# Late scores of a stick-breaking attention kernel: two heads in the two halves of TensorE's rows

### What is the reference?

```python
proj = x @ w_in                      # q | k | v | gate, each 1024 wide
z = q @ k.T * HEAD_DIM ** -0.5       # per head
past = key_position < query_position
log_1mb = where(past, log_sigmoid(-z), 0)
rev_cs = cumsum(log_1mb, axis=-1, reverse=True)
w = where(past, exp(log_sigmoid(z) + rev_cs - log_1mb), 0)
o = w @ v
y = (o * silu(g)) @ w_out
out = layer_norm(ALPHA * x + y, ln_g, ln_b)
```

### What was edited?

The second half of K is kept as `k2_hi` and `k2_lo`, both over both heads, and q as `q_hi` and `q_lo` over both heads beside the diagonal one. The late scores of both heads are now one step of three products for each head; each contracts over the 64 partitions of its head, and the heads alternate, into two banks. Copies and subtractions for K's second half go over 128 partitions at once, and a clearing of `q_own` goes away. In the order of steps the two late scores stand together, a little later or earlier than before, and always behind other work after chunk 0 (a single one of these places is shown).

```diff
+    def late_z(p):
+        return [("z", p, 1), ("z", p, 2)]
...
-    steps += [("z", 2, 1), ("k", 3, (0, 0)), ("z", 2, 2), ("k", 3, (0, 1)), ("k_read", 3, 0),
+    steps += [("k", 3, (0, 0)), *late_z(2), ("k", 3, (0, 1)), ("k_read", 3, 0),
...
-    steps += [("values", 6, 0), ("values", 6, 1), ("z", 7, 1), ("z", 7, 2), ("o_read", 6, 0), ("o_read", 6, 1),
+    steps += [("values", 6, 0), ("values", 6, 1), *late_z(7), ("o_read", 6, 0), ("o_read", 6, 1),
...
 
         k_hi = sb("k_hi", [P, HALF], F32R)
         k_lo = sb("k_lo", [P, HALF], F32R)
-        k_both = sb("k_both", [P, 2, HALF], F32R)
+        k2_hi = sb("k2_hi", [P, HALF], F32R)
+        k2_lo = sb("k2_lo", [P, HALF], F32R)
 
 
         q_diag = sb("q_diag", [P, 2, P], F32R)
-        q_own = sb("q_own", [P, 2, 2, P], F32R)
+        q_hi = sb("q_hi", [P, P], F32R)
+        q_lo = sb("q_lo", [P, P], F32R)
         qg = sb("qg", [P, 4 * P])
         silu = sb("silu", [P, SILUS, ROWS])
         vv = sb("vv", [P, KT, 2 * V_PAIRS, 2 * HEAD], F32R)
...
 
         def k_parts(p, h):
 
-            return CHUNKS * p + (1, CHUNKS)[h]
+            return 2 * p + h + 1
 
         def hi_count(part, n, u):
 
...
                     mm = nc.tensor.transpose(ps[:, GB, i * P:(i + 1) * P], qg[:, i * P:(i + 1) * P], ident[:, :])
                 mm.then_inc(qg_turned, 1)
 
-            def scores(p, c):
-                n = CHUNKS * p + c
-                if c == 0:
-
-                    pe.wait_ge(qg_split, p + 1)
-
-                pe.wait_ge(k_split, n + 1)
+            def scores(p):
+                n = CHUNKS * p
+
+                pe.wait_ge(qg_split, p + 1)
+
+                pe.wait_ge(k_split, k_parts(p, 0))
                 if n >= len(ZB):
 
                     pe.wait_ge(sigmoids_done, n - len(ZB) + 1)
                 else:
 
                     pe.wait_ge(v_split, n + 1)
-                products = 3 if c == 0 else 2
-                for product in range(products):
-                    if c == 0:
-
-                        q = q_diag[:, (0, 0, 1)[product], :]
-                        k = (k_hi, k_lo, k_hi)[product][:, :]
-                    else:
-
-                        q = q_own[:, c - 1, product, :]
-                        k = k_both[:, c - 1, :]
-                    mm = nc.tensor.matmul(ps[:, ZB[n % 2], :], q, k, start=(product == 0),
-                                          stop=(product == products - 1))
+                for product in range(3):
+
+                    q = q_diag[:, (0, 0, 1)[product], :]
+                    k = (k_hi, k_lo, k_hi)[product][:, :]
+                    mm = nc.tensor.matmul(ps[:, ZB[n % 2], :], q, k, start=(product == 0), stop=(product == 2))
                 mm.then_inc(z_done, 1)
+
+            def late_scores(p):
+                n = CHUNKS * p + 1
+
+                pe.wait_ge(k_split, k_parts(p, 1))
+
+                pe.wait_ge(sigmoids_done, n)
+                if p == 0:
+
+                    pe.wait_ge(v_split, FIRST_TILES)
+                for product in range(3):
+                    for head in range(2):
+
+                        q = (q_hi, q_hi, q_lo)[product][mine(head), :]
+                        k = (k2_hi, k2_lo, k2_hi)[product][mine(head), :]
+                        mm = nc.tensor.matmul(ps[:, ZB[(n + head) % 2], :], q, k, start=(product == 0),
+                                              stop=(product == 2))
+                        if product == 2:
+                            mm.then_inc(z_done, 1)
 
             def turn(p, i):
 
...
                     project_first_v()
                 elif step == "turn_qg":
                     turn_qg(p)
-                elif step == "z":
-                    scores(p, i)
+                elif step == "z" and i == 0:
+                    scores(p)
+                elif step == "z" and i == 1:
+                    late_scores(p)
                 elif step == "turn_w":
                     turn(p, i)
                 elif step == "values":
...
 
                     act.wait_ge(z_done, CHUNKS * p if h else CHUNKS * (p - 1) + 1)
                 bank = (TB if p == 1 else PROJ)[h]
-                if h == 0:
-                    copy(k_hi[:, :], ps[:, bank, :]).then_inc(k_hi_done, 1)
-                else:
-                    for head in range(2):
-                        copy(k_both[mine(head), head, :], ps[mine(head), bank, :]).then_inc(k_hi_done, 1)
+                copy((k_hi, k2_hi)[h][:, :], ps[:, bank, :]).then_inc(k_hi_done, 1)
 
             def v_high(g, j):
 
...
                     act.wait_ge(qg_split, p)
                 else:
 
-                    act.wait_ge(cleared, 2)
+                    act.wait_ge(cleared, 1)
                 if p >= SILUS:
 
                     act.wait_ge(gated_parts, 2 * (p - SILUS + 1))
 
                 act.wait_ge(qg_turned, p + 1)
                 q, g = turned_qg(p)
+                copy(q_hi[:, :], q)
                 for head in range(2):
-                    src = q[mine(head), :]
-                    copy(q_diag[mine(head), 0, mine(head)], src[:, 0:LATE])
-                    copy(q_own[mine(head), head, 0, :], src)
-                    copy(q_own[mine(1 - head), head, 0, :], src)
+                    copy(q_diag[mine(head), 0, mine(head)], q[mine(head), 0:LATE])
                 nc.scalar.activation(silu[:, p % SILUS, :], g, ACT.Sigmoid).then_inc(q_hi_done, 1)
 
             def sigmoids(p, c):
...
 
             def k_low(p, h):
                 bank = (TB if p == 1 else PROJ)[h]
-                if h == 0:
-
-                    dve.wait_ge(k_hi_done, CHUNKS * p + 1)
-                    nc.vector.tensor_tensor(k_lo[:, :], ps[:, bank, :], k_hi[:, :].bitcast(F32),
-                                            ALU.subtract).then_inc(k_split, 1)
-                else:
-                    for head in range(2):
-
-                        dve.wait_ge(k_hi_done, CHUNKS * p + head + 2)
-                        hi, lo = k_both[mine(head), head, :], k_both[mine(1 - head), head, :]
-                        nc.vector.tensor_tensor(lo, ps[mine(head), bank, :], hi.bitcast(F32),
-                                                ALU.subtract).then_inc(k_split, 1)
+                hi, lo = ((k_hi, k_lo), (k2_hi, k2_lo))[h]
+
+                dve.wait_ge(k_hi_done, k_parts(p, h))
+                nc.vector.tensor_tensor(lo[:, :], ps[:, bank, :], hi[:, :].bitcast(F32), ALU.subtract).then_inc(k_split, 1)
 
             def q_low(p):
 
                 dve.wait_ge(q_hi_done, p + 1)
                 q, g = turned_qg(p)
                 for head in range(2):
-                    src, hi = q[mine(head), :], q_own[mine(head), head, 0, :].bitcast(F32)
-                    nc.vector.tensor_tensor(q_diag[mine(head), 1, mine(head)], src[:, 0:LATE], hi[:, 0:LATE],
-                                            ALU.subtract)
-                    nc.vector.tensor_tensor(q_own[mine(head), head, 1, :], src, hi, ALU.subtract)
+                    nc.vector.tensor_tensor(q_diag[mine(head), 1, mine(head)], q[mine(head), 0:LATE],
+                                            q_hi[mine(head), 0:LATE].bitcast(F32), ALU.subtract)
+                nc.vector.tensor_tensor(q_lo[:, :], q, q_hi[:, :].bitcast(F32), ALU.subtract)
                 nc.vector.tensor_tensor(silu[:, p % SILUS, :], g, silu[:, p % SILUS, :], ALU.mult).then_inc(qg_split, 1)
 
             def weights(p, c):
...
             nc.vector.memset(keep[:, :, 0:1], 0.0)
             nc.vector.memset(eps[:, :], EPS)
             nc.vector.memset(q_diag[:, :, :].bitcast(F32), 0.0).then_inc(cleared, 1)
-            nc.vector.memset(q_own[:, :, 1, :].bitcast(F32), 0.0).then_inc(cleared, 1)
             for h in HALVES:
                 cols = slice(h * HALF, (h + 1) * HALF)
 
...
             for n in range(1, KT):
                 x_low(n)
 
-            dve.wait_ge(cleared, 2)
+            dve.wait_ge(cleared, 1)
             for step, p, i in STEPS:
                 if step == "split_wo":
                     wo_low(p)
```

More of the change, by code:

```diff
@@ L124, in schedule @@
               *tile(0, 2), ("qg", 0, 2), ("qg", 0, 3), v_tile(0, 3)[0], ("turn_qg", 0, 0), ("q_read", 0, 0), *v_tile(0, 3)[1:],
[L125 to L128, removed]
+              ("v_read", 0, 3), ("z", 0, 0), ("turn_qg", 1, 0), *v_tile(0, 4)[:2], *late_z(0),
+              *v_tile(0, 4)[2:], ("k_read", 1, 0), ("v_read", 0, 4), ("k_read", 1, 1), ("q_read", 1, 0), *tile(0, 5),
+              *turn(0, 0, 1), ("z", 1, 0), *qg_splits(1, 0, 1), *v_tile(0, 6), *turn(0, 2), ("v_read", 0, 6),
+              *late_z(1), ("qg", 1, 0), ("qg", 1, 1), *v_tile(0, 7), *qg_splits(1, 2, 3), ("v_read", 0, 7), ("split_w", 1, (V_, 0))]
     steps += [("k", 2, (0, 0)), ("qg", 1, 2), ("qg", 1, 3), ("split_w", 1, (V_, 1)), *values(0), ("gate", 0, 0), *qg_splits(2, 0),
@@ L138, in schedule @@
               *values(2), ("gate", 2, 0), ("z", 3, 0)]
-    steps += [("qg", 2, 2), ("z", 3, 1), ("qg", 2, 3), ("z", 3, 2), ("split_w", 1, (V_, 2)), ("k", 4, (0, 0)),
```

(11 more changed lines are left out.)

### What does the profiler show before the change?

How to read it: one execution, slowest core, us unless ns; L and a number is a source line. 1 busy time by engine, 2 the same in 40 slices (tenths; PEclk the granted TensorE clock), 3 DMA queues, 4 the chain that set the end, 5 groups by cost and what they waited for, 6 DMA issues and landing times.

```text
span 266.2 us, 3384 instructions; the slowest of 8 cores (264.8 to 266.2 us)
## 1 busy us (share of the span) xinstructions
PE 257.2 (97%) x1246; PEld 214.3 (81%) x1246; DVE 172.2 (65%) x261; ACT 135.7 (51%) x254; POOL 29.0 (11%) x38
## 2 busy tenths in 40 slices
PE   8999999999999999999999999999999999999990
PEld 8777888888888888888888878888888888888870
DVE  0337496318799357987977495216473556999775
ACT  2555586134776267756846272306335446587430
POOL 0450000000000021410600400000000040600200
PEclk9999999999999999999999999999999999999997
DMA  4998995500006853500632107000703231506202
GB/s 64 286 327 219 315 315 166 175 0 1 1 2 158 118 169 109 158 0 2 191 89 62 56 0 217 23 0 21 176 0 81 79 89 68 161 6 172 98 2 79
DMA packets 9087, 28.32 MB, mean 106 GB/s; under 512 B 1008, under 2 KB 1904, under 8 KB 9072
## 3 DMA queue, kind: packets, MB, share of 16 engines
q1 hardware_dynamic: 9072, 28.12, 37.9%
HBM read 27.59 MB, written 0.52 MB: 106 GB/s over the span
## 4 chain that ended last, share of the span: by engine, by line
PE 91%; DMA 4%; DVE 2%; SPq 1%; ACT 0%; issue 0%; DVEq 0%
PE ps L519 31%; PE ps L578 29%; PE ps L615 8%; PE ps L696 5%; PE ps L655 5%; PE ps L595 4%; PE ps L671 4%; PE ps L711 4%; DMA x_raw<-in_xT 4%; SPq L457 1%; PE ps L629 1%; DVE y L1071 1%; DVE x_lo L926 0%; DVE y L1099 0%; ACT x_hi L752 0%; SPq L473 0%
## 5 line engine op out<-in xcount | busy, mean ns | idle before, releaser
L519 PE MATMUL ps<-x_hi,w_hi 128*128 128x512 f32 x112 | 43.8, 401 | 0.4 <-ACT x_hi L752 0.4
L578 PE MATMUL ps<-w_hi,x_hi 128*128 128x512 f32 x112 | 44.1, 394 | 0.0
L578 PE MATMUL ps<-w_hi,x_lo 128*128 128x512 f32 x112 | 43.7, 390 | 0.0
L578 PE MATMUL ps<-w_lo,x_hi 128*128 128x512 f32 x112 | 43.6, 389 | 0.0
L519 PE MATMUL ps<-x_lo,w_hi 128*128 128x512 f32 x112 | 42.7, 392 | 0.1
L519 PE MATMUL ps<-x_hi,w_lo 128*128 128x512 f32 x112 | 42.6, 391 | 0.0
L977 DVE TENSOR_TENSOR_SCAN keep<-keep,first 128x512 f32<-128x512 f32 (+1 forms) x24 | 30.3, 1261 | 5.3 <-ACT take L841 5.2
L752 ACT ACTIVATE w_hi<-w_raw 128x1024 fp32r<-128x1024 f32 (+2 forms) x30 | 26.3, 891 | 9.6 <-DMA w_raw<-in_w_k 4.3
L752 ACT ACTIVATE vv<-ps 128x512 fp32r<-128x512 f32 x16 | 9.6, 600 | 39.4 <-PE ps L578 39.1
L434 POOL TENSOR_TENSOR o_whole<-osum 128x128 f32<-128x128 f32 x7 | 6.1, 878 | 207.8 <-DVE osum L1006 207.8
L992 DVE TENSOR_TENSOR vv<-ps,vv 128x512 fp32r<-128x512 f32 x16 | 11.0, 690 | 25.2 <-ACT vv L752 25.1
(11 more groups left out here) (108 smaller groups left out, 427.7 us busy)
## 6 DMA issues: line engine op xcount, KB each, us to landing
w_raw<-in_w_qg SPq DMA_DIRECT2D x9, 512.0 KB, 4.8
x_raw<-in_xT SPq DMA_DIRECT2D x7, 512.0 KB, 8.2
w_raw<-in_w_out SPq DMA_DIRECT2D x7, 512.0 KB, 3.7
third_raw<-in_w_qg SPq DMA_DIRECT2D x5, 512.0 KB, 5.8
w_raw<-in_w_v SPq DMA_DIRECT2D x4, 512.0 KB, 6.9
w_raw<-in_w_k SPq DMA_DIRECT2D x4, 512.0 KB, 3.6
v_raw<-in_w_v SPq DMA_DIRECT2D x3, 512.0 KB, 12.6
qg_raw<-in_w_qg SPq DMA_DIRECT2D x2, 512.0 KB, 14.5
```

Source lines behind the costliest of these rows:

```text
L519: mm = nc.tensor.matmul(ps[:, bank, :], w, x, start=(k == 0 and product == 0), stop=last)
L578: mm = nc.tensor.matmul(ps[:, PROJ[kt % 2], :], x, w, start=(k == 0 and product == 0), stop=(k == KT - 1 and product == 2))
```

### What were the times without the change?

| | |
|---|---|
| median of 3 runs | 268.48 us (268.32 to 270.62) |
| the profiled execution | 268.21 us, span 266.2 us |
| spans of the 8 cores | 264.8 to 266.2 us, granted clock 0.991 to 0.996 |
| TensorE matmul (PE) busy | 257.2 us, 97%, 1,246 matmuls |
| TensorE weight loads (PEld) busy | 214.3 us, 81% |
| VectorE (DVE) busy | 172.2 us, 65%, 261 instructions |
| ScalarE (ACT) busy | 135.7 us, 51%, 254 instructions |
| GpSimd (POOL) busy | 29.0 us, 11% |

### Faster or slower?

Slower: a run takes 0.89% more time than it did.

The changed kernel takes 270.74 us (270.28 to 272.36, 18 runs) against 268.36 us (268.07 to 270.62, 18 runs) before: ratio 1.0089, 95% interval 1.0073 to 1.0106. It is 2.4 us slower.

What follows compares the result with a forecast made beforehand. The prediction took TensorE to bound the kernel: 1.8 us saved in steps less 1.6 us for height changes gave about -0.2 us, with -0.4 us of waiting -0.6 us, 267.9 us; it predicted 267.8 us, range 266.2 to 270.2 us.

Steps and rivals of the forecast that it cites:

- TensorE bounds the kernel from end to end: Whole kernel: TensorE busy 97% of the span, waits 1.6 us, all at the start; late scores' queue cost sets the time.
- The two heads run side by side and six products take three steps, saving 1.8 us: Late scores on TensorE: 0.68 us for a pair instead of 0.91 us; eight pairs save 1.8 us.
- A change of height costs 0.1 us, 1.6 us in all: TensorE before and behind each pair's late scores: full array to halves and back, estimated 0.1 us at both changes.
- the 0.16 us that the prediction worked out for a full drain: TensorE at a height change: a product takes 0.39 us but 0.227 us of the stream, so full drain costs 0.16 us.
- TensorE does not wait for the other engines but once, for 0.43 us, and that ends: Last pair: 0.43 us wait for the second k_both; one subtraction over both heads should end it, -0.4 us.
- The other side, 271.7 us, because the halves do not overlap: Late scores: six steps instead of four add 3.6 us, about 271.7 us; slower by over 1% had chance 0.18.
- the main sum: Whole kernel: -0.2 us from late scores after height changes, -0.4 us from the last pair's wait; -0.6 us, 267.9 us.

### Why was the prediction wrong?

**What was measured, and its main cause.** The change made the kernel 2.4 us slower (270.74 against 268.36 us). The main cause is the change of TensorE's array height before and behind each pair's late scores. A pair's late scores had been four products over all 128 rows of the array; they became six over 64 rows, three in each half, between other products that use all 128. A change of height costs 0.20 us, two for a pair and sixteen in all 3.3 us. The one step of the stream (0.227 us from one product's start to the next) that a pair saves gives back only 1.8 us: 1.5 us net. With four products over all 128 rows in their place, and all else of the changed kernel kept, the time was 268.8 us, the kernel before's within the interval (ratio 1.0009, 0.9985 to 1.0032); with a second pair of changes and one more step put into each pair's scores it was 275.3 us.

**The rest is waits.** Three grew, by 0.28, 0.27 and 0.31 us (pairs 2, 4 and 6), and one in the last pair shrank by 0.20 us: 0.7 us net. With the 1.5 us this makes 2.2 us, as much as the median span of the cores grew (265.6 to 267.8 us), and within the interval of the measured difference (2.0 to 2.8 us). In the changed kernel the first head's scores are complete only with the third side-by-side step, so all that follows on ScalarE and VectorE is later, and TensorE waits for VectorE. With the products of one half alone, the same changes of height and the first bank ready after the second step, the grown waits were almost gone, and the kernel took 269.7 us. The new order of steps by itself, given to the kernel before, costs about as much (269.0 against 268.2 us, by 0.5 us more waiting in each of pairs 2 and 6), but with the lighter splitting and full-height products it costs nothing. These shares overlap and are not to be added.

**Step by step.**

- *TensorE bounds the kernel from end to end*: right. ScalarE and VectorE lost 19 us of work together, and the time went up.
- *The two heads run side by side and six products take three steps, saving 1.8 us*: right. Six products were through in 0.9 us, and three on one half alone took the same. That a step is worth this much shows in three full-height products instead of four: the distances over six pairs fell by 1.3 us, 0.22 us each. The Trainium skill, TensorEngine Tiling (Array Packing), section Key Properties, states that tiles operate independently; the trace agrees, with both halves' products starting at the same 152.55, 152.88 and 153.12 us.
- *A change of height costs 0.1 us, 1.6 us in all*: this is the step that failed. It costs 0.20 us, 3.3 us in all. The 0.1 us was read from the step from transposes to scores, 0.32 in place of 0.23 us. That is only the second half of the cost: there the load began with its product (237.38 and 237.40 us), and the next load could not run ahead. A change of height has a first stretched step in front of it, 0.32 us, in which the first load too is held back: it starts with its own product and not a step ahead. The same section of the Trainium skill says that changing the tiling mode drains TensorE. The trace agrees as far as it goes, with the loads idle for 0.35 and 0.37 us before they start, where in the stream it is 0.04; but the 0.16 us that the prediction worked out for a full drain, and the 0.1 us that it then took, both lie under the 0.20 us of the two stretched steps.
- *TensorE does not wait for the other engines but once, for 0.43 us, and that ends*: half right. That wait ended with four full-height products, worth 0.27 us; in the changed kernel 0.20 us of that was won. But the list of waits, which showed only 1.6 us at the start, had hidden another (0.28 us for a part of the values, `vv`), and the prediction had no term for waits that grow because the late scores' first bank is ready later, 0.9 us in all.
- *The other side, 271.7 us, because the halves do not overlap*: the time went that way, but for another reason, as the halves do overlap. That sum also left out the 1.6 us for changes of height, which the main sum had; with it, it would have been 273.3 us. The main sum with the sizes measured is 268.4 - 1.8 + 3.3 - 0.2 + 0.9 = 270.6 us, near the 270.7 us measured.

### What carries over to other kernels?

Count each change of array height like a product: two changes here cost 0.41 us, nearly two products of 512 columns, so here a block of half-height products had to save two steps between its ends before it paid, and it saved one. Search a stream that looks gapless by the distances between starts and by the loads' idle times, not by the list of waits. When a block of scores is regrouped, ask as well when its first part is ready, not only how long the block takes.

### What did the runs show of the hardware?

- Each half of the array works off its own products in order. Put into the program as three of one head and then three of the other, the products started in pairs, one of each half, at the same distances as when they alternated (152.25, 152.59, 152.82 us; alternating 152.55, 152.88, 153.12), and the kernel took 270.4 us against 270.7. The Trainium skill, TensorE: Matmul & The Clock Gate, section The mechanism, says that matmuls are strictly first in, first out in start and end. For the starts of products in different halves this run shows otherwise, as the fourth product of the program starts with the first, and the measurement decides.
- A change of array height costs 0.20 us, the same with one half or both at work: 0.09 us in front of the first product and 0.11 us in front of the second. The second part, a product of 0.50 us with the next 0.34 us behind, also appears where TensorE resumes after a wait (157.65 and 157.99 us in the kernel before, 120.02 and 120.36 in the changed one).
